# A hybrid attention and state-space layer on 8 cores: VectorE's intermediate results written back into their PSUM banks

## The edit

Number and order of the instructions stay the same on every engine. Results that VectorE or ScalarE wrote to SBUF, only for VectorE to read them back, are written into the PSUM bank in which the data already lies:
- the tanh of a conv tile goes into the tile's own `ubank` (taken once all taps are in `conv_slot`), and the gate reads it there. The wait of that tanh for a free `th` buffer falls away;
- the masked product `cbm` goes back into `bank_s`, and `cross` waits for `g_ready` in place of `cbm_ready`;
- `rb` goes back into `bank_y` or `bank_s`; `rf_lo` is made from the projection bank and the bias in place of `rf`;
- branch 3's sum, `merged`, and the final sum of branch 5 go back into the branch's bank, and `merge_ssd`, `mix_hi` and `mix_lo` read them there.

So the banks are held longer: `drained` names the later signal (`gated` for x tiles, `rflo_ready` for k and q, `mix_ready` or `mixlo_ready` for the attention branches).

```diff
@@ drained
-            if kind == "x":
-                return conv_done, TILE[key] + 1
-            if kind in ("z", "gate"):
+            if kind in ("x", "z", "gate"):
                 return gated, GATED[key] + 1
 ...
             if kind == "k":
-                return rf_ready, 1
+                return rflo_ready, 1
             if kind == "q":
-                return rf_ready, 2 + 4 * key[1] + key[2]
+                return rflo_ready, 2 + 4 * key[1] + key[2]
 ...
+            if kind == "br" and key[1] in (3, 4):
+                return mix_ready, KT * (key[1] - 3) + key[2] + 1
+            if kind == "br" and key[1] == 5:
+                return mixlo_ready, key[2] + 1
@@ cross
-                pe.wait_ge(*cbm_ready.at(s))
+                pe.wait_ge(*g_ready.at(s))
@@ conv_tanh
-                tanh(key, slice(lo, T), conv_slot(key)[:, lo:T])
+                act.activation(ubank[UNIT[key] % UBANKS][:, lo:T], conv_slot(key)[:, lo:T], ACT.Tanh
+                               ).then_inc(*th_ready.done())
@@ conv_gate
-                dve.wait_ge(*conv_done.at(TILE[key] + 1))
-                gate(key, slice(lo, T), part, part)
+                dve.wait_ge(*th_ready.at(GATED[key] + 1))
+                dve.scalar_tensor_tensor(part, ubank[UNIT[key] % UBANKS][:, lo:T], 1.0, part, ALU.add, ALU.mult
+                                         ).then_inc(*gated.done())
@@ g_matrix
-                dve.tensor_tensor(cbm[:, :], bank_s[:, 0:P], causal[:, :], ALU.mult).then_inc(*cbm_ready.done())
+                dve.tensor_tensor(bank_s[:, 0:P], bank_s[:, 0:P], causal[:, :], ALU.mult).then_inc(*cbm_ready.done())
 ...
@@ add_branch
-                    dve.tensor_tensor(acc, acc, bank, ALU.add).then_inc(*acc_ready.done())
+                    dve.tensor_tensor(acc if br < 3 else bank, acc, bank, ALU.add).then_inc(*acc_ready.done())
@@ rotate_low
-                dve.tensor_tensor(rf_lo[:, cols], rf[:, r % 2, cols], rf_hi[:, cols].bitcast(F32), ALU.subtract
-                                  ).then_inc(*rflo_ready.done())
+                dve.scalar_tensor_tensor(rf_lo[:, cols], ubank[UNIT[key] % UBANKS][:, cols], bias,
+                                         rf_hi[:, cols].bitcast(F32), ALU.add, ALU.subtract).then_inc(*rflo_ready.done())
@@ rotate_b
-                dve.tensor_tensor(rb[:, 0:n], (bank_y, bank_s)[r % 2][:, 0:n], trg[:, 1, at:], ALU.mult).then_inc(*done_link())
+                dve.tensor_tensor(bank, bank, trg[:, 1, at:], ALU.mult).then_inc(*done_link())
 ...
@@ merge_branch
-                dve.wait_ge(*mix_ready.at(KT * (br - 3) + m - 1))
-                dve.scalar_tensor_tensor(merged[:, m % 2, :], th_a[:, m, :], 1.0, ubank[UNIT[key] % UBANKS][:, 0:OWN],
-                                         ALU.add, ALU.mult).then_inc(*acc_ready.done())
+                bank = ubank[UNIT[key] % UBANKS][:, 0:OWN]
+                dve.scalar_tensor_tensor(bank, th_a[:, m, :], 1.0, bank, ALU.add, ALU.mult).then_inc(*acc_ready.done())
                 dve.wait_ge(*acc_ready.at(BRANCH[key] + 1))
                 dve.wait_ge(*mix_ready.at(KT * (br - 4) + m + 1))
-                dve.tensor_tensor(acc_s[:, m, :], acc_s[:, m, :], merged[:, m % 2, :], ALU.add).then_inc(*mix_ready.done())
+                dve.tensor_tensor(acc_s[:, m, :] if br == 4 else bank, acc_s[:, m, :], bank, ALU.add
+                                  ).then_inc(*mix_ready.done())
@@ merge_ssd
-                dve.scalar_tensor_tensor(acc_s[:, m, :], th_s[:, m, :], 1.0, acc_s[:, m, :], ALU.add, ALU.mult
+                dve.scalar_tensor_tensor(acc_s[:, m, :], th_s[:, m, :], 1.0,
+                                         ubank[UNIT[("br", 3, m)] % UBANKS][:, 0:OWN], ALU.add, ALU.mult
                                          ).then_inc(*mix_ready.done())
 ...
```

More of the change, by code:

```diff
@@ L254, in program @@
         xw = place("xw", [P, NT, HG * HD])
-        merged = place("merged", [P, 2, OWN], at=o_xw)
         ys_hi = place("ys_hi", [P, 4, OWN], F32R)
@@ L281, in program @@
         ra = place("ra", [P, 2, HALO], at=at + 2560)
-        rb = place("rb", [P, HALO], at=at + 5120)
         pbuf = place("pbuf", [P, 2, 4, P], at=o_h + 16 * K)
@@ L1206, in _ @@
                 act.wait_ge(*mix_ready.at(2 * KT + m + 1))
-                act.activation(mix_hi[:, m, :], acc_s[:, m, :], ACT.Copy).then_inc(*mixhi_ready.done())
+                act.activation(mix_hi[:, m, :], ubank[UNIT[("br", 5, m)] % UBANKS][:, 0:OWN], ACT.Copy).then_inc(*mixhi_ready.done())
             act.activation(std[:, 0, 0:1], eps[:, :], ACT.Sqrt)
@@ L1516, in g_matrix @@
                 dve.wait_ge(*ydiag_filled.at(s))
-                dve.tensor_tensor(gmat[:, :, :], dif[:, :, :], cbm[:, :].unsqueeze(1).to_broadcast([P, HG, P]),
+                dve.tensor_tensor(gmat[:, :, :], dif[:, :, :], bank_s[:, 0:P].unsqueeze(1).to_broadcast([P, HG, P]),
                                   ALU.mult).then_inc(*g_ready.done())
@@ L1650, in rotate_low @@
             def rotate_low(r):
+                key = ("q",) + divmod(r - 1, 4) if r else ("k",)
+                bias = par("b_q", r - 1) if r else par("b_k")
                 cols = slice(0, OWN if r else HALO)
@@ L1653, in rotate_low @@
                 dve.wait_ge(*perm_filled.at(r))
-                dve.tensor_tensor(rf_lo[:, cols], rf[:, r % 2, cols], rf_hi[:, cols].bitcast(F32), ALU.subtract
-                                  ).then_inc(*rflo_ready.done())
+                dve.scalar_tensor_tensor(rf_lo[:, cols], ubank[UNIT[key] % UBANKS][:, cols], bias,
+                                         rf_hi[:, cols].bitcast(F32), ALU.add, ALU.subtract).then_inc(*rflo_ready.done())
             def rotate_b(r):
                 n, at = (OWN, CH) if r else (HALO, 0)
+                bank = (bank_y, bank_s)[r % 2][:, 0:n]
                 dve.wait_ge(*perm_filled.at(r + 1))
-                dve.wait_ge(*rot_ready.at(r))
-                dve.tensor_tensor(rb[:, 0:n], (bank_y, bank_s)[r % 2][:, 0:n], trg[:, 1, at:], ALU.mult).then_inc(*done_link())
+                dve.tensor_tensor(bank, bank, trg[:, 1, at:], ALU.mult).then_inc(*done_link())
                 dve.wait_ge(*ra_ready.at(r + 1))
@@ L1674, in _ @@
                     dst = slice(HD * half, HD * half + HD)
-                    ins = dve.tensor_tensor(kz[dst, 2 * kv + half, :], ra[src, 0, :], rb[src, :], ALU.add)
+                    ins = dve.tensor_tensor(kz[dst, 2 * kv + half, :], ra[src, 0, :], bank_y[src, 0:HALO], ALU.add)
             ins.then_inc(*rot_ready.done())
@@ L1749, in _ @@
                     dve.tensor_tensor(qbuf[:, :, j, :], ra[:, r % 2, 0:OWN].rearrange("p (c q) -> p c q", q=CH),
-                                      rb[:, 0:OWN].rearrange("p (c q) -> p c q", q=CH), ALU.add).then_inc(*rot_ready.done())
+                                      (bank_y, bank_s)[r % 2][:, 0:OWN].rearrange("p (c q) -> p c q", q=CH), ALU.add).then_inc(*rot_ready.done())
                     if j < 3:
@@ L1791, in mix_lo_part @@
                 dve.wait_ge(*mixhi_ready.at(m + 1))
-                dve.tensor_tensor(mix_lo[:, m, :], acc_s[:, m, :], mix_hi[:, m, :].bitcast(F32), ALU.subtract
+                dve.tensor_tensor(mix_lo[:, m, :], ubank[UNIT[("br", 5, m)] % UBANKS][:, 0:OWN], mix_hi[:, m, :].bitcast(F32), ALU.subtract
                                   ).then_inc(*mixlo_ready.done())
```

## The program it belongs to

```
q, k, v, g_attn, z, xbc, dt_raw, g_merge = split_columns(h @ w_in, IN_WIDTHS)
q, k = partial_rotary(q + bq), partial_rotary(k + bk);  v = v + bv
y_attn = sliding_window_sink_attention(q, k, v, sinks) * silu(g_attn)
xs, bm, cm = split_columns(silu(causal_depthwise_conv(xbc, conv_w, conv_b)), ...)
y = ssd_chunked_scan(xs, dt, a, bm, cm) + xs * d_skip
y_ssd = group_rms_norm(y * silu(z)) * norm_w
g_a, g_s = split(sigmoid(g_merge + b_merge))
mixed = g_a * (y_attn @ w_br_attn) + g_s * (y_ssd @ w_br_ssd)
x = standardize(ALPHA * x + gate * (mixed @ w_out)) * ln_g + ln_b
```

## The kernel as it stood

| | us |
|---|---|
| median of 3 runs | 986.35 (985.59 to 987.03) |
| the profiled execution, its time | 987.66 |
| its span, slowest core (core 4) | 985.8 |
| spans of the 8 cores | 974.3 to 985.8 |
| busy on core 4: TensorE | 890.8 (90%) |
| VectorE | 690.3 (70%) |
| GpSimd | 391.8 (40%) |
| ScalarE | 388.4 (39%) |

### Profiler output for the unedited kernel

One profiled execution on the slowest core, in us unless ns is written; L12 is line 12 of the kernel. 1 busy time (PEld: TensorE's weight loads), 2 busy tenths in 40 slices (PEclk: granted clock), 3 DMA queues, 4 the chain that ended last, 5 costly groups with the idle time before them and its releaser, 6 DMA issues. The chain is left out here.

```text
span 985.8 us, 13458 instructions; the slowest of 8 cores (974.3 to 985.8 us)
## 1 busy us (share of the span) xinstructions
PE 890.8 (90%) x4888; PEld 748.7 (76%) x4888; DVE 690.3 (70%) x1164; ACT 388.4 (39%) x711; POOL 391.8 (40%) x211
## 2 busy tenths in 40 slices
PE   0378999999999999999999899899899979989975
PEld 0357787777787787778777797787787769979975
DVE  5867977676765686766667527858859766988854
ACT  2455744441332332233424244325235344645441
POOL 2644965400012100022105642634625675685652
PEclk9678999999999999999999999999999999999988
DMA  8699754693442563433444474463453344444541
GB/s 274 234 310 337 251 201 179 230 310 144 171 168 95 203 224 136 163 134 128 150 154 136 124 242 129 136 214 122 140 209 107 108 150 124 134 137 128 167 135 54
DMA packets 53009, 169.88 MB, mean 172 GB/s; under 512 B 5040, under 2 KB 14544, under 8 KB 51408
## 3 DMA queue, kind: packets, MB, share of 16 engines
q1 hardware_dynamic: 44576, 164.80, 49.8%
q10 hardware_dynamic: 8368, 4.23, 1.6%
HBM read 146.96 MB, written 22.05 MB: 171 GB/s over the span
## 5 line engine op out<-in xcount | busy, mean ns | idle before, releaser
L1843 POOL TENSOR_TENSOR w_lo<-w_raw,w_hi 128x1024 fp32r<-128x1024 f32 x106 | 261.7, 2478 | 277.1 <-ACT w_hi L915 276.7
L589 PE MATMUL ubank<-h_hi,w_hi 128*128 128x512 f32 (+3 forms) x944 | 348.9, 370 | 0.0
L591 PE MATMUL ubank<-h_hi,w_lo 128*128 128x512 f32 (+3 forms) x944 | 338.4, 358 | 0.0
L590 PE MATMUL ubank<-h_lo,w_hi 128*128 128x512 f32 (+3 forms) x944 | 337.8, 358 | 0.0
L590 PEld LDWEIGHTS ubank<-h_lo,w_hi 128*128 128x128 f32 x944 | 180.6, 191 | 25.8 <-issue 2.6
L589 PEld LDWEIGHTS ubank<-h_hi,w_hi 128*128 128x128 f32 x944 | 180.4, 191 | 26.0 <-issue 2.6
L591 PEld LDWEIGHTS ubank<-h_hi,w_lo 128*128 128x128 f32 x944 | 180.0, 191 | 26.1
L1414 DVE SCALAR_TENSOR_TENSOR conv<-ubank,prm,conv 128x509 f32<-128x509 f32 (+2 forms) x192 | 143.7, 749 | 26.2 <-ACT hist L1062 19.7
L1057 ACT ACTIVATE conv<-ubank,prm 128x512 f32<-128x512 f32 x64 | 49.8, 777 | 253.5 <-PE ubank L591 253.5
L915 ACT ACTIVATE w_hi<-w_raw 128x1024 fp32r<-128x1024 f32 x106 | 110.9, 1054 | 47.5 <-PE ubank L591 35.0
L1852 POOL TENSOR_TENSOR h_lo<-hf,h_hi 128x512 fp32r<-128x512 f32 x28 | 37.7, 1348 | 187.9 <-DVE h_hi L1269 187.9
(11 more groups left out here) (233 smaller groups left out, 1369.8 us busy)
## 6 DMA issues: line engine op xcount, KB each, us to landing
w_raw<-w_tiles SPq DMA_DIRECT2D x106, 512.0 KB, 3.6
w_hi<-w_parts SPq DMA_DIRECT2D x60, 512.0 KB, 3.3
w_lo<-w_parts SPq DMA_DIRECT2D x60, 512.0 KB, 4.4
ada_w<-w_ada SPq DMA_DIRECT2D x12, 1024.0 KB, 17.4
w_parts<-w_hi SPq DMA_DIRECT2D x20, 512.0 KB, 2.7
w_parts<-w_lo SPq DMA_DIRECT2D x20, 512.0 KB, 4.4
xn<-x SPq DMA_DIRECT2D x4, 2048.0 KB, 14.4
csb<-cs_dram ACTq DMA_DIRECT2D x8, 512.0 KB, 5.5
```

The source lines that it names most:

```text
L589: pe.matmul(out_ap, a_hi, m_hi, start=first, stop=False)
L590: pe.matmul(out_ap, a_hi, m_lo, start=False, stop=False)
L591: return pe.matmul(out_ap, a_lo, m_hi, start=False, stop=last)
L1843: pool.tensor_tensor(w_lo[:, l % SLOTS, 0:n], w_raw[:, l % SLOTS, 0:n], w_hi[:, l % SLOTS, 0:n].bitcast(F32), ALU.subtract).then_inc(*lo_r ...
```

## Measured

Run time went down by 1.5%.

The changed kernel takes 971.21 us (median of 970.84, 971.21 and 971.31) where the kernel before took 986.35 beside it: a ratio of 0.985 (95% interval 0.982 to 0.987), 15.1 us less. Forecast were 973.8 us and 12.5 less. The profiled execution took 970.84 us, its slowest core, core 0, 969.0; rows of the changed kernel are of that core where no other is named. Executions in which one half of the chip ran at a lower clock are left out of every comparison here.

A forecast was written before the change was run, and what follows sets the result against it. TensorE was taken to bound the kernel, idle for 14 us in the scan stage and 21 in attention. Terms: -17.6 + 28.5 - 24.7 + 1.3 = -12.5 us, from 986.35 to 973.8 us; 964 to 982 us held eight in ten.

The forecast's parts named there:

- The two mechanisms: Last two stages: a PSUM operand ends VectorE's waits for GpSimd; banks held longer make TensorE wait.
- the places of the waits: Last block, groups 1 to 3: projections of tiles 4 and 5 wait for VectorE's gate, 3.0 and 3.8 us.
- Scan, gain: Last block with the scan: 12.9 us of TensorE's waits to turn x tiles go, plus 4.7 of clock; 17.6 us.
- The clock's share: Scan stage: three low-clock stretches behind long turning waits vanish, 1.55 us each, 4.7 us gained.
- Scan, loss: Last block, groups 1 to 3: six waits for held banks, 20.5 us, plus 8.0 of low clock; 28.5 us.
- The clock term: Scan stage: five of the six new waits lower TensorE's clock, 1.6 us each, 8.0 us lost.
- The blocks before 500 us: Blocks of projections, 100 to 500 us: TensorE busy 398.32 of 400 us, so nothing faster on VectorE can show.
- Attention, gain and loss: Attention stage: waits of 20.5 us and 4.2 of clock go, gain 24.7; held banks and GpSimd lose 1.3 us.
- The allowance of 1.0 us for GpSimd: Attention queries: GpSimd's weight split and cosine products nearly match TensorE's pace, so new waits may cost 1.0 us.
- The key tile's bank: Attention, first query projection: waits 1.0 us for rf_lo to free the bank, 0.3 us net.
- The 65 ns: Each rewritten VectorE instruction, by the skill's overheads, 65 ns slower than undisturbed; the rows showed 6 ns or less.

The follow-up runs named there:

- the gate first: Changed kernel, but tanh and gate of tiles 2 and 3 in groups 1 to 3 of the last block precede the next tile's taps: 940.9 us.
- the conv part undone: Changed kernel with the conv tanh back in SBUF (th) and the x banks released by conv_done again: 948.3 us.
- the conv part alone: Kernel before the change with only the conv tanh moved into the x banks, which gated then releases: 998.8 us.
- the kernel kept busy: Changed kernel plus 11 and 14 unread matmuls before projecting tiles 4 and 5 of groups 1 to 3 in the last block: 958.9 us.

## Looking back

### Why the prediction came out as it did

The time lies 2.6 us below the forecast. The two mechanisms and the places of the waits were right. Of the terms, some were mis-sized and one step missed; that the total came so near is partly luck, since the scan came out 2.7 us worse than the net of its two terms (+13.6 against 28.5 - 17.6 = +10.9), the attention 1.6 better and the part before the scan 3.9 better.

- **Scan, gain.** Forecast 17.6 us, waits and clock. The scan was 261.0 us before and is 245.4 with the gate first, where nothing of the new waits is left but 1.5 us: 15.6. With the conv part undone it is 249.4 us long. So 11.6 us of the gain come without the conv part (gmat falls from 2.65 to 1.22 us), and the rest from the conv gates. The clock's share was sized too high: I had counted three stretches at the low clock on core 4, 4.7 us. The eight cores have one to three of them in this stage, 15 in all, and the cores with one are 3 us faster through it than those with three (260.3 against 263.5 us).
- **Scan, loss.** Forecast 28.5; from 245.4 to 274.6 it is 29.2. The waits came six times and at the place named, with 2.8 and 3.6 us where I had 3.0 and 3.8 (19.2 against 20.5 in all, on each of the eight cores). The clock term was mis-sized: I took five falls at 1.6 us, 8.0 in all. On the core shown there were six, and only those behind the 2.8 us waits cost 1.6. Those behind the 3.6 us waits cost 2.7 to 2.9, since the low clock lasted at least 5.5 us there instead of some 3.4; the sum is 13.1 us. I had priced each fall by the earlier trace rows, mostly from waits of 2.5 to 2.8 us. The row with 5.5 us at 0.52, at the end, could have warned me that a stretch can be longer. The other cores differ. Of the 24 waits of 2.8 us, 18 were followed by a low clock, each at a cost of 1.5 to 1.7 us; of the 24 waits of 3.6 us all were, 19 at 2.6 to 2.9 us and five at 1.4 to 1.6. So five falls a core were about right (42 of 48), and the price of one was too low. Nor is the high price certain behind the long wait: with the conv part alone the waits are the same, and there 20 of the 24 long ones cost 1.4 to 1.6 us and only four 2.7 to 2.9. What decides between the two is open. On core 7 of the changed kernel the same tiles cost 7.4 us, with two of six at full clock. One of these, tile 4 of group 2 on core 7:

```profile
670.08 0.50 PE L589 MATMUL ubank<-h_hi,w_hi 128*128 128x512 f32 x1 [2.81 <-DVE conv L1451]
...
675.66 0.60 PE L644 MATMUL bank_x<-ident,conv 128*128 128x128 f32 x4
```

  It takes 5.58 us behind the same wait. By the median of the cores the clock cost 10.6 us (from the kernel kept busy), and 19.2 + 10.6 = 29.8 us is near the loss measured, 29.2.
- **The blocks before 500 us.** This step missed. I wrote that nothing that VectorE does faster there can show. The first part became 3.9 us shorter, and the conv part alone accounts for 3.2 of them (466.0 to 462.8). I looked at a table that begins at 100 us, and at idle time on one core only. Small waits from 60 us on went, as on core 4 before

```profile
PE bank_x L644 <- DVE xw L1479: 1.0, 3, 0.4
PE bank_y L559 <- DVE xn L1258: 0.7, 1, 0.7
```

  and after

```profile
PE bank_x L644 <- DVE xw L1482: 0.3, 1, 0.3
```

  which is 1.4 us, about a third of it. The rest hides behind a wait for bc of up to 3.2 us, which differs from core to core in both kernels, so it takes all eight cores to see it. In their mean this part is 4.0 us shorter: TensorE's idle time in it fell from 4.4 to 2.0 us, its time at 1.2 GHz from 6.4 to 4.3 us, of which half is lost, and some 0.5 us went elsewhere.
- **Attention, gain and loss.** Forecast 23.4 us net, measured 25.0. The allowance of 1.0 us for GpSimd in the query stage was not needed: from the first partners to the first scores it takes 16.3 us instead of 26.7, and there is no wait for GpSimd. The key tile's bank cost a wait of 0.8 us (1.0 forecast), and the stretch around it grew from 3.8 to 4.1 us, the 0.3 of the prediction. On the other side 1.5 us of ptb_lo and 0.9 of mix_lo stayed, which I had struck out completely. Ahead of that ptb_lo stands one of VectorE's instructions that the change does not touch:

VectorE, then GpSimd, in order of time, changed kernel:

```profile
890.28 1.11 DVE L1704 SCALAR_TENSOR_TENSOR nbias<-top,negsink 128x4 f32<-128x4 f32 x1
```

```profile
889.00 2.37 POOL L1849 TENSOR_TENSOR w_lo<-w_raw,w_hi 128x1024 fp32r<-128x1024 f32 x1 [5.18 <-ACT w_hi L915]
```

Four columns take 1.11 us, where the shortest takes 0.16: `top` and `negsink` both lie in SBUF, and the instruction ends at 891.4, with GpSimd's. VectorE still waits where two operands were left in SBUF. This one was not tried with an operand in PSUM, so its worth is open.

**The lock-out and the price of an operand in PSUM.** The rule that VectorE and GpSimd lock each other out over a shared pair of ports (the Trainium skill, SBUF — State Buffer, "Who interferes with whom") holds here in each of its halves: an instruction with one operand in PSUM shows no excess (678 to 684 ns, 64 times), and with both in SBUF the excess follows the length of one GpSimd instruction (1990 ns at 2.4 us, 974 ns at 1.3 to 1.4 us). The 65 ns by which an operand in PSUM was to make an instruction slower, an estimate from the overheads of about 60 and 125 ns in the Trainium skill (Perfetto Trace Analysis, "Optimizing Scalar/DVE Operations"), do not show: 681 ns stand against 682 at 512 columns, and 421 against 424 at 256. The measurement decides. The Trainium skill (ScalarE: Activation LUTs, "Step-by-step: what each stage is for") says that ScalarE writes PSUM faster than SBUF; this trace agrees, with 602 ns against 630.

### What to carry to other kernels

When VectorE's instruction has a minimum of 0.7 us and a maximum of 2.4, look at what GpSimd executes at that moment: moving one operand into PSUM removes the wait, and shorter GpSimd instructions cut it without any other change (some 25 us here, for four lines). Then ask of each bank that is held longer who frees it, and what stands ahead of that instruction on its engine. With the freeing gate first, moving the tanh of the conv tiles was worth 7 us over leaving it in SBUF (940.9 against 948.3). In the order of the change it cost 30 us against that (971.2 to 940.9), because the freeing gate stood behind 2.3 us of taps at six places.
The waits of TensorE of 2.8 and 3.6 us had a second price here in its clock. On the core shown it was 0.6 to 0.8 of the wait itself, so such waits are worth removing first.

### What the runs showed of the hardware beyond that

- The same wait of TensorE did not have the same price each time. Behind 2.8 us the clock fell 18 of 24 times in the changed kernel (a cost of 1.5 to 1.7 us); behind 3.6 us it fell each time, at 1.4 to 1.6 or at 2.6 to 2.9 us. The long stretch came 19 of 24 times in the changed kernel, 4 of 24 with the conv part alone, and never behind 2.8 us. Matmuls whose results nobody reads kept the low clock from coming at all.
- A 128x512 tanh of ScalarE took 602 ns (median) into PSUM and 630 into SBUF.
- A GpSimd subtraction of 1024 columns in two halves cost 12% more of GpSimd's time (291.8 against 261.7 us), and that was nowhere on the path.
- VectorE's slow instructions with two operands in SBUF ended a fixed time after GpSimd's: 0.55 us for 512 columns, 0.28 for 256, and 15 to 24 ns for four (56 of 64 of these on the eight cores of the kernel before). So even an instruction of four columns can take 1.11 us in place of 0.16.
